# Sample attention in paired groups with three score buffers, and fourteen deferred output projections

**Trace summary.** How to read it: one execution, slowest core, us unless ns; L and a number is a source line. 1 busy time by engine, 2 the same in 40 slices (tenths; PEclk the granted TensorE clock), 3 DMA queues, 4 the chain that set the end, 5 groups by cost and what they waited for, 6 DMA issues and landing times.

```text
span 2384.5 us, 82427 instructions; the slowest of 8 cores (2377.8 to 2384.5 us)
## 1 busy us (share of the span) xinstructions
PE 2161.3 (91%) x29845; PEld 1206.5 (51%) x30224; DVE 1091.8 (46%) x2194; ACT 2093.9 (88%) x2337; POOL 702.7 (29%) x1167
## 2 busy tenths in 40 slices
PE   5878899999999999999999888999999999999997
PEld 3544455555555555555555444555555555455553
DVE  4564576666656665555555323232323322323224
ACT  3647788888888888998999898999999999999995
POOL 4881453234433353234343212020202020202000
PEclk9988899999999999999999999999999999999998
DMA  9953322322222221112221111011110201111111
GB/s 282 279 166 125 103 77 70 104 78 77 68 67 86 87 78 60 58 61 62 58 60 51 39 41 55 30 38 47 46 56 24 78 11 65 38 47 38 64 37 72
DMA packets 85026, 177.80 MB, mean 75 GB/s; under 512 B 16160, under 2 KB 36384, under 8 KB 84640
## 3 DMA queue, kind: packets, MB, share of 16 engines
q1 hardware_dynamic: 84640, 172.51, 23.0%
HBM read 124.24 MB, written 48.23 MB: 72 GB/s over the span
## 4 chain that ended last, share of the span: by engine, by line
PE 48%; ACT 28%; issue 10%; POOL 5%; DVE 4%; DMA 3%; SPq 1%; ACTq 1%; DVEq 0%; POOLq 0%
ACT arena L990 27%; PE psum L823 16%; PE psum L794 16%; PE psum L932 3%; PE psum L975 3%; PE psum L906 2%; PE psum L865 2%; PE psum L921 1%; ACT arena L1025 1%; DMA arena<-hts 1%; PE psum L840 1%; PE psum L940 1%; PE psum L873 1%; DMA ysp<-arena 1%; POOL arena L1295 1%
## 5 line engine op out<-in xcount | busy, mean ns | idle before, releaser
L990 ACT ACTIVATE arena<-psum 128x1024 bf16<-128x1024 f32 x2048 | 1973.1, 1070 | 173.9 <-PE psum L794 121.2
L823 PE MATMUL psum<-arena 128*128 128x65 bf16 x16384 | 1014.2, 196 | 11.2 <-DVE arena L1244 3.1
L823 PEld LDWEIGHTS psum<-arena 128*128 128x128 bf16 x16384 | 717.8, 98 | 510.1 <-issue 442.3
L794 PE MATMUL psum<-arena 64*128 64x256 bf16 x8192 | 811.8, 274 | 112.5 <-ACT arena L990 76.2
L794 PEld LDWEIGHTS psum<-arena 64*128 64x128 bf16 x8192 | 254.6, 94 | 479.1 <-issue 457.6
L975 PE MATMUL psum<-arena 128*128 128x512 bf16 x601 | 219.6, 382 | 6.7 <-DVE arena L1231 5.4
L1377 POOL TENSOR_SCALAR arena<-arena 128x1 f32<-128x1 f32 x48 | 14.4, 300 | 649.7 <-DVE arena L1271 649.7
L1325 POOL TENSOR_SCALAR arena<-arena 128x1 f32<-128x1 f32 x96 | 20.0, 209 | 535.4 <-DVE arena L1107 506.5
L1259 DVE TENSOR_TENSOR arena<-psum,arena 128x512 f32<-128x512 f32 x96 | 66.0, 687 | 207.3 <-PE psum L975 195.0
L932 PE MATMUL psum<-arena 128*128 128x256 bf16 x768 | 141.3, 271 | 0.1
L1211 DVE COPY arena<-psum 128x512 f32<-128x512 f32 x96 | 66.2, 690 | 149.3 <-PE psum L932 113.0
(11 more groups left out here) (94 smaller groups left out, 2189.8 us busy)
## 6 DMA issues: line engine op xcount, KB each, us to landing
arena<-xs SPq DMA_DIRECT2D x80, 512.0 KB, 4.0
arena<-xp SPq DMA_DIRECT2D x64, 512.0 KB, 5.1
yp<-arena SPq DMA_DIRECT2D x32, 512.0 KB, 2.8
hts<-arena SPq DMA_DIRECT2D x48, 256.0 KB, 4.6
arena<-hts SPq DMA_DIRECT2D x24, 512.0 KB, 4.1
arena<-w_in SPq DMA_DIRECT2D x32, 256.0 KB, 6.6
yo<-arena SPq DMA_DIRECT2D x16, 512.0 KB, 2.8
arena<-mt SPq DMA_DIRECT2D x24, 256.0 KB, 4.1
```

The costliest lines, as they stand in the source:

```text
L794: ins = e.matmul(bank(b)[:, o:o + 256], kT[jb][64 * ab:64 * ab + 64, kt * 128:(kt + 1) * 128], qT[C % 2][64 * ab:64 * ab + 64, hp, :], sta ...
L823: ins = e.matmul(acc(H, t, ab), pT[i % NPT][:, o:o + 128], vx[jb][:, kt, ab, :], start=(kt == 0 and t == 0 and ab == 0), stop=(kt == nkt(C ...
L990: e.activation(pT[i % NPT][:, 0:512 * len(g)], bank(S_BASE[i % 2], len(g)), AF.Exp, scale=0.125).then_inc(S["ex"], 1)
```

**Starting point.**

| | us |
|---|---|
| median of 3 runs | 2388.23 (2387.57 to 2388.47) |
| profiled execution | 2386.02 |
| span of its slowest core | 2384.5 |
| PE busy | 2161.3 (91%) |
| ACT busy | 2093.9 (88%) |
| DVE busy | 1091.8 (46%) |
| PE's share of the chain that ended last | 48% |
| ACT's share of it | 28% |

**Reference program.**

```python
def _mixer_layer(x, ln_w, w_in, q_norm, k_norm, w_f, b_f, w_out):
    h = _rmsnorm(x, ln_w)
    proj = jnp.einsum("bsd,de->bse", h, w_in)
    q, k, v, g_a, u_f, g_f = jnp.split(proj, SPLITS, axis=-1)
    q = _apply_rope(_rmsnorm(q.reshape(B, S, N_Q_HEADS, HEAD_DIM), q_norm), cos, sin)
    k = _apply_rope(_rmsnorm(k.reshape(B, S, N_KV_HEADS, HEAD_DIM), k_norm), cos, sin)
    y_attn = _block_attention(q, k, v) * jax.nn.silu(g_a)   # softmax(q k^T / 8) v, 8 query heads on 2 KV heads
    y_four = _fourier_mix(u_f, w_f, b_f) * jax.nn.silu(g_f) # 2D FFT over tokens and channels, then a small matmul
    y = jnp.concatenate([y_attn, y_four], axis=-1)
    return x + jnp.einsum("bse,ed->bsd", y, w_out)          # the output projection

y = _rmsnorm(_mixer_layer(x, ...), final_norm)              # for x_prompt (8, 4096, 1024) and x_sample (2, 8192, 1024)
```

**Patch.** In the sample's half (groups from `G2` on) three sets of two score banks are used in turn. One bank, number 6, holds the sums, and one, number 7, serves the background. Scores of group i wait for the exp of group i-3 instead of i-2. Groups are worked in pairs: the scores of two groups are issued together, then the values of one and the values of the other; background pieces stand behind each. A cycle (two groups) takes up to three pieces of a long item (3, 3 and 2 for its eight), or one short item. `DEFERRED` grows from 8 chunks (8 to 15) to 14 (2 to 15), so six more chunks' output projections (32 matmuls each) leave the prompt's windows 3 to 8 and are placed in the sample's. A sample window has 62 cycles for background. Its own items take 28, and 3 go to each half tile of a deferred projection, so windows 16 to 20 get 11 of these each and window 21 one.

```diff
--- before.py
+++ after.py
@@ -106,7 +106,6 @@
 
 
 SIZES = (2, 2)
-S_BASE = (0, SIZES[0])
 ACC = sum(SIZES)
 N_ACC = 2
 BG = list(range(ACC + N_ACC, 8))
@@ -118,8 +117,19 @@
     GROUPS.append(UNITS[_k:_k + _n])
     _k += _n
 NG = len(GROUPS)
+G2 = NG // 2
 GROUP_OF = {u: i for i, g in enumerate(GROUPS) for u in g}
 UNIT_NO = {u: n for n, u in enumerate(UNITS)}
+
+
+def s_base(i):
+
+    return 2 * (i % 2) if i < G2 else 2 * ((i - G2) % 3)
+
+
+def acc_bank(H):
+
+    return ACC + H % N_ACC if H < 4 * NC_P else 6
 
 
 PARTS = {"tr": 2, "kv": 4, "kg": 5, "u": 8, "u4": 8, "q": 8, "ga": 8, "gf": 8, "out": 8, "fx": 2, "fo": 2}
@@ -135,7 +145,7 @@
     return x[-1] == PARTS[x[0]] - 1
 
 
-DEFERRED = [8, 9, 10, 11, 12, 13, 14, 15]
+DEFERRED = [2, 3, 4, 5, 6, 7, 8, 9, 10, 11, 12, 13, 14, 15]
 
 
 def pass1(lo, hi):
@@ -236,7 +246,12 @@
     return out
 
 
-ROOM = 123
+FIRST, LAST = 1, 62
+
+
+def cycles(xs):
+
+    return sum(1 if PARTS.get(x[0], 1) <= 2 else 3 for x in xs if cost(x) > 0 and (x[0] not in PARTS or last_part(x)))
 
 
 def deferred():
@@ -253,11 +268,11 @@
         todo[0] = [("dl", C) for C in DEFERRED[:2]] + todo[0]
     given = {}
     for C in range(NC_P, NCH):
-        room = ROOM - sum(cost(x) > 0 for x in window(C))
+        room = LAST - FIRST + 1 - cycles(window(C))
         given[C] = []
-        while todo and (room >= 8 or C == NCH - 1):
+        while todo and (room >= 3 or C == NCH - 1):
             given[C] += todo.pop(0)
-            room -= 8
+            room -= 3
     return given
 
 
@@ -398,6 +413,15 @@
         self.upto(i + 2, i + 1)
         for u in GROUPS[i]:
             self.unit(u)
+
+    def pair(self, i, at):
+
+        self.upto(i + 3, i + 1)
+        self.upto(i + 3, i + 3)
+        for g in (i, i + 1):
+            for u in GROUPS[g]:
+                self.unit(u)
+                self.plan += at.pop(UNIT_NO[u], [])
 
     def cycle(self, i, burst, at):
 
@@ -423,6 +447,27 @@
                 self.plan += held
                 held = []
         assert not held
+
+
+def place_pairs(C, xs, at):
+
+
+    g0 = GROUP_OF[C, 0, 0]
+    need, room = cycles(xs), LAST - FIRST + 1
+    assert need <= room, (C, need, room)
+    used, done, now = 0, {}, UNIT_NO[GROUPS[g0][-1]]
+    for x in xs:
+        if cost(x) > 0:
+            part = x[-1] if x[0] in PARTS else 0
+            if part == 0:
+                start = FIRST + used * room // need
+                used += 1 if PARTS.get(x[0], 1) <= 2 else 3
+            now = UNIT_NO[GROUPS[g0 + 2 * (start + part // 3) + (part % 3 == 2)][-1]]
+            pos = now
+        else:
+            pos = max([now] + [done[k] + n for k, n in AFTER.get(x[0], lambda y: [])(x) if k in done])
+        done[x[:-1] if x[0] in PARTS else x] = pos
+        at.setdefault(pos, []).append(x)
 
 
 def make_plan():
@@ -455,27 +500,27 @@
         c += cost(x)
     at, given = {}, deferred()
     for C in range(NCH):
-        m = inside_long(beside_long(merge(window(C), sides[C])) if C < NC_P else merge(window(C), given[C]))
+        if C >= NC_P:
+            place_pairs(C, beside_long(merge(window(C), given[C])), at)
+            continue
+        m = inside_long(beside_long(merge(window(C), sides[C])))
         lo, hi = UNIT_NO[C, 0, 0], UNIT_NO[C, 3, nkt(C) - 1]
         tot = float(sum(cost(x) for x in m))
         if C == 0:
             lo = UNIT_NO[GROUPS[N_EARLY][0]] - 6
         c, span = 0.0, hi - lo - 12
         done = {}
-        slots, k = sum(cost(x) > 0 for x in m), 0
-        g0, g1 = GROUP_OF[C, 0, 0], GROUP_OF[C, 3, nkt(C) - 1]
         for x in m:
             now = lo + 6 + int(c / tot * span)
-            if C >= NC_P:
-                now = UNIT_NO[GROUPS[g0 + 3 + int(k * (g1 - g0 - 7) / slots)][-1]]
-                k += cost(x) > 0
             if x[0] in AFTER:
                 now = max([now] + [done[k] + n for k, n in AFTER[x[0]](x) if k in done])
             done[x[:-1] if x[0] in PARTS else x] = now
             at.setdefault(now, []).append(x)
             c += cost(x)
-    for i in range(N_EARLY, NG, 2):
+    for i in range(N_EARLY, G2, 2):
         att.cycle(i, False, at)
+    for i in range(G2, NG, 2):
+        att.pair(i, at)
     assert not at
     plan += att.late + tail(NCH - 1)
     return plan
@@ -554,6 +599,10 @@
     if _x[0] == "S" and len(_banks) == 8:
         PRE_USE = dict(LAST_USE)
         _banks = BG
+    if _x == ("S", G2 + 2):
+        assert 6 not in _open.values()
+        _banks = BG[1:]
+        OLD_USE = LAST_USE[6]
     _key = None
     if _x[0] in ("y1", "kt", "qt", "yt", "qc"):
         _key = _x
@@ -746,11 +795,11 @@
         return psum[:, 512 * i:512 * (i + n)]
 
     def acc(H, t, ab):
-        return bank(ACC + H % N_ACC)[:, (t * 2 + ab) * 65:(t * 2 + ab + 1) * 65]
+        return bank(acc_bank(H))[:, (t * 2 + ab) * 65:(t * 2 + ab + 1) * 65]
 
     def piece(i, u, ab, sz):
 
-        return S_BASE[i % 2] + (ab * sz + u) // 2, (ab * sz + u) % 2 * 256
+        return s_base(i) + (ab * sz + u) // 2, (ab * sz + u) % 2 * 256
 
     def job(T):
         return 0 if T < NP else 1
@@ -776,11 +825,13 @@
 
             g = GROUPS[i]
             if i < 2:
-                for b in range(S_BASE[i], S_BASE[i] + SIZES[i]):
+                for b in range(s_base(i), s_base(i) + SIZES[i]):
                     if PRE_USE.get(b) is not None:
                         e.wait_ge(S[freed(PRE_USE[b])[0]], freed(PRE_USE[b])[1])
+            elif i == G2 + 2:
+                e.wait_ge(S["ac"], 4 * NC_P)
             else:
-                e.wait_ge(S["ex"], i - 1)
+                e.wait_ge(S["ex"], i - 1 if i < G2 + 2 else i - 2)
             for n, (C, hp, kt) in enumerate(g):
                 jb = 0 if C < NC_P else 1
                 if hp == 0 and kt == 0:
@@ -808,8 +859,10 @@
             if C == 0 and hp == 0:
                 e.wait_ge(S["vx"], kt + 1)
             if kt == 0:
-                if H >= N_ACC:
-                    e.wait_ge(S["ac"], H + 1 - N_ACC)
+                if H == 4 * NC_P:
+                    e.wait_ge(S[freed(OLD_USE)[0]], freed(OLD_USE)[1])
+                elif H >= N_ACC:
+                    e.wait_ge(S["ac"], H + 1 - N_ACC if H < 4 * NC_P else H)
                 elif PRE_USE.get(ACC + H) is not None:
                     e.wait_ge(S[freed(PRE_USE[ACC + H])[0]], freed(PRE_USE[ACC + H])[1])
                 if hp == 0:
@@ -819,7 +872,7 @@
             for t in range(2):
                 for ab in range(2):
                     b, o = piece(i, u, ab, len(g))
-                    o += (b - S_BASE[i % 2]) * 512 + t * 128
+                    o += (b - s_base(i)) * 512 + t * 128
                     ins = e.matmul(acc(H, t, ab), pT[i % NPT][:, o:o + 128], vx[jb][:, kt, ab, :],
                                    start=(kt == 0 and t == 0 and ab == 0), stop=(kt == nkt(C) - 1), skip_group_check=True)
             ins.then_inc(S["pv"], 1)
@@ -987,7 +1040,7 @@
                 e.wait_ge(S["qk"], i + 1)
                 if i >= NPT:
                     e.wait_ge(S["pv"], UNIT_NO[GROUPS[i - NPT][-1]] + 1)
-                e.activation(pT[i % NPT][:, 0:512 * len(g)], bank(S_BASE[i % 2], len(g)), AF.Exp, scale=0.125).then_inc(S["ex"], 1)
+                e.activation(pT[i % NPT][:, 0:512 * len(g)], bank(s_base(i), len(g)), AF.Exp, scale=0.125).then_inc(S["ex"], 1)
             elif k == "st" and x[1] < NP:
                 T = x[1]
                 e.wait_ge(S["x_in", XSLOT["x", T]], XVAL["x", T])
@@ -1034,10 +1087,10 @@
                 e.wait_ge(S["y"], H)
             if hp == 0:
                 e.wait_ge(S["gs"], GATE["ga", 2 * C + 1] + 1)
-            a4 = bank(ACC + H % N_ACC)[:, 0:260].rearrange("p (n d) -> p n d", d=65)
+            a4 = bank(acc_bank(H))[:, 0:260].rearrange("p (n d) -> p n d", d=65)
             e.reciprocal(rcp, a4[:, :, 64]).then_inc(S["rc"], 1)
             e.tensor_tensor(acs.rearrange("p (t ab) d -> p t ab d", t=2),
-                            bank(ACC + H % N_ACC)[:, 0:260].rearrange("p (t ab d) -> p t ab d", t=2, d=65)[:, :, :, 0:64],
+                            bank(acc_bank(H))[:, 0:260].rearrange("p (t ab d) -> p t ab d", t=2, d=65)[:, :, :, 0:64],
                             sga[C % 2].rearrange("p t (ab c) -> p t ab c", ab=2)[:, :, :, hp * 64:(hp + 1) * 64],
                             ALU.mult).then_inc(S["ac"], 1)
 
```

**After the run.** New time over old: 0.9955, so close to no change.

The kernel takes 2378.22 us (median of 5 runs, 2375.30 to 2381.58) against 2388.47 us before: ratio 0.9955, 95% interval 0.9940 to 0.9969. It is faster by 10 us, where 25 us were forecast and 2352 us was the lowest time thought likely, 2384 us the highest.

The account below looks back on a forecast made before the run. The prediction took TensorE to set the pace in the prompt's attention and ScalarE in the sample's. From 2388 us it took 28 us off for the prompt and added 3 us for hand-offs: 2363 us, range 2352 to 2384.

Parts of the forecast that it names:

- The saving in the prompt: Prompt's chunk windows 3 to 8, without output projections: 0.073 us less per exp group, 4.7 us per chunk, 28 us for six.
- The order in pairs makes room in the sample: Sample: pairing saves about 0.11 us per change, so a three-piece cycle takes 1.82 us, under two exps' 1.84 us.
- the forecast's way to the other side: Sample: pairing saves nothing, 1.92 us cycles give 26 us back, background-bank waits add some 15 us; 2401 us; slower: chance 0.11.
- 3 us for hand-offs: Sample: 3 us allowed for hand-offs of the single background bank and the single sums bank.

**Why the prediction was wrong.**

In what follows a chunk is 256 queries (0 to 15 the prompt's, 16 to 23 the sample's), its window is the time of its attention, and a piece is one matmul of the background work laid into a window. Stretches are means over the eight cores.

**The saving in the prompt: right per chunk, counted once too often.** The forecast took 4.7 us for each of six chunks that lose a projection, 28 us. Chunks 4 to 8 gave 23.8 us, 4.8 us each. The sixth, chunk 3, gave nothing: it took 76.9 us instead of 76.2. The projection had also been what lay between the load of the next chunk's hidden tiles and the matmuls that use them. Without it the load, which stood in SyncE's order behind a store of another tile, was late; TensorE stood 3.6 to 5.0 us and then ran at half clock. With the load one item earlier (and a second bank at the end) that chunk took 71.1 us instead of 77.1. Later windows lack the projection too, but have no such store ahead of the load, and the windows 9 to 15 from which the price was read did not show this case.

**The order in pairs makes room in the sample: right.** The forecast was 1.82 us for a cycle of two groups with three pieces, under the 1.84 us of two exps, because pairing saves one change between scores and values each way. The trace shows 1.80 us, against 2.02 us in the old order, and chunks with 152 background pieces take 119.6 us (18, 19 and 22), as before with 120 pieces. With `DEFERRED` grown to 14 chunks but the old order and banks, they took 124 us or 1.94 us a cycle (the forecast's way to the other side had 1.92), and the whole kernel 2403.1 us, slower than before. So both halves are needed: the new order and banks with only the old eight chunks deferred took 2394.87 us, the larger deferral in the old order 2403.1 us, both together 2378.22 us.

**3 us for hand-offs: mis-sized, and at the end not looked for.** This is the step that failed, the larger of the two terms that were off (the other is chunk 3). The change leaves the sample with one bank for sums and one for background, and the forecast priced all that comes of the new order and banks with a round 3 us. It cost 10.4 us: 4.3 up to the last exp and 6.2 behind it (both rounded). Within the sample, chunk 20 lost 2.1 us at the release of the single sums' bank (2.3 us also with the old eight chunks deferred), and chunk 21 lost 3.8 us at a load that came late; with that load issued earlier it took 120.0 us instead of 122.7. The stretch from the last exp to the end grew from 24.7 to 30.9 us. Of this 2.8 us went with a second bank for the closing projections. Another 3.9 us went with VectorE's closing sums and scalings of two output tiles put ahead of a Fourier item instead of behind it; the stretch then took 24.3 us. VectorE's lateness, 4.2 us behind the last values instead of 0.9, is no hand-off of a bank: it was 0.2 us with the new order and banks alone and 0.2 us with the larger deferral alone, and appeared only with both. So the two single banks cost about 5 us (2.8 and 2.1) where 3 were allowed, and the rest is order: items that stood ahead of what TensorE waited for, which the forecast had put at nothing. The forecast had taken the end as unchanged, though nothing overlaps there and one bank can only alternate. The Trainium skill, "Perfetto Trace Analysis", Matmuls, advises that independent matmul groups rotate through different PSUM banks so that evacuation overlaps; this end shows what it costs not to, 0.94 us for each half tile after the first.

**How the two add up.** The forecast was -25 us, the mean span fell by 11.0. Of the 14 us between, 5.4 are chunk 3 (0.7 longer instead of 4.7 shorter) and 7.4 the new order and banks (10.4 instead of 3). The phase up to chunk 1 was 3.4 us longer, and chunks 4 to 8 and 9 to 15 together 2.0 us better than the sum had them.

**The way in which a full chunk is filled was described wrongly ahead of the forecast.** The windows from 17 on hold a projection of their own, so the deferred half tiles are eleven in window 16, seven in each of 17 to 22 and three in 23. A full chunk has 152 pieces as stated, but seven chunks are full, not five. The sum did not hang on it, since full chunks kept ScalarE's pace; the strongest counter case, reckoned for five, would have been larger.

**The main cause of the outcome.** The kernel is 10 us faster because five chunks of the prompt lose 4.8 us each, 24 us, while the paired order lets the sample take the work without a slower pace. Some 10 us of this are given back in the sample and behind it. A sixth chunk's 5 us are lost to one late load. With a second bank at the end, that load earlier and the last scalings reordered, the kernel took 2361.76 us, 0.9895 of before (0.9876 to 0.9913). That this is within 2 us of the forecast is a coincidence: the sample is still 3.8 us and the phase up to chunk 1 still 2.1 us above before, and the chunks 9 to 15, which the change does not touch, were 3.4 us shorter in that execution.

**What stays open.** The load phase, up to chunk 1, was 3.4 us longer after than in the only profiled execution before (275.9 us). All six further kernels have 277.6 us or more there. The list that fixes the order of the work is the same in all eight kernels up to chunk 2, so neither the deferral nor the layout explains it by its order; what does was not looked into. Nor is it settled what would end the stall of chunk 20.

**What to carry to other kernels.**

When work is taken out of a stage, ask what its time had covered: here it had hidden a load's 4 to 5 us, and the price read from neighbouring windows missed that. A scheme with a single bank is cheap only while another engine sets the pace; the closing stretch, where nothing overlaps, needs its own buffers and its own order. An item that only has to be done some time should not stand ahead of the release on which the pacing engine waits. Two changes that each leave a wait alone can make it together, as with VectorE's last items here, so a run with each half alone does not clear both.

**What the hardware showed that had not been expected.**

A wait of a few microseconds on TensorE can cost more than itself. In the changed kernel it waited 5.0 us at 461 us and 2.4 us at 1866 us on core 2; behind the first the granted clock was 0.50 in one stretch of 5 us and 0.89 in the next, behind the second 0.56 and 0.76. The first kind cost one and a half times its length: a mean wait of 4.0 us in chunk 3 was all but gone with the earlier load, and the chunk fell by 6.0 us. The second did not: chunk 20, with its 2.4 us, lost 2.1 us. The Trainium skill, "TensorE: Matmul & The Clock Gate", Part 1, has two levels and puts the lower one after idleness; the level of 0.50 here agrees.

The lost time also differs from core to core. The profiled execution's spans reach from 2362.7 to 2378.8 us, against 2377.8 to 2384.5 before, and the metric takes the slowest: the mean fell by 11.0 us, the slowest core by 5.7. Some 3 us of the slowest core's excess came from its closing projections, which took 15.0 us against 11.5 to 12.0 on the others and ran at a mean granted clock of 0.60 where the other cores had 0.86 to 0.90.
